# Stage C of a two-layer trunk: exponent rows read from memory, and the output projection in one piece after a chunk's own products

**Trace summary.** How to read it: one execution, slowest core, us unless ns; L and a number is a source line. 1 busy time by engine, 2 the same in 40 slices (tenths; PEclk the granted TensorE clock), 3 DMA queues, 4 the chain that set the end, 5 groups by cost and what they waited for, 6 DMA issues and landing times.

```text
span 2321.6 us, 36705 instructions
## 1 busy us (share of the span) xinstructions
PE 2206.4 (95%) x12020; PEld 1861.9 (80%) x12020; DVE 1409.7 (61%) x1660; ACT 854.9 (37%) x1460; POOL 959.0 (41%) x677
## 2 busy tenths in 40 slices
PE   6999979989999999999979999899899999999998
PEld 6988868878788877888779888688787888778887
DVE  4137854347777777676550378533477777776764
ACT  4134342235666642121151343422356666421210
POOL 4235522122555454554342355221225555554542
PEclk9999988989999999999979999899899999999999
DMA  6322332223677788877342223323237777888763
GB/s 252 104 73 72 102 111 78 95 82 109 231 242 241 242 299 321 315 273 267 150 139 95 73 72 105 107 78 95 82 117 241 243 242 242 301 328 319 271 269 141
DMA packets 225228, 418.93 MB, mean 180 GB/s; under 512 B 24664, under 2 KB 166616, under 8 KB 216800
## 3 DMA queue, kind: packets, MB, share of 16 engines
q1 hardware_dynamic: 209888, 394.47, 48.0%
q10 hardware_dynamic: 15232, 23.16, 2.8%
HBM read 264.40 MB, written 157.37 MB: 182 GB/s over the span
## 4 chain that ended last, share of the span: by engine, by line
PE 57%; issue 24%; POOL 13%; DVE 2%; ACT 1%; SPq 1%; ACTq 0%; POOLq 0%; DMA 0%; DVEq 0%
PE ps L1193 29%; PE ps L1503 20%; POOL w1s L1145 9%; POOL w2s L1149 3%; PE ps L1288 1%; POOL w1s L1139 1%; PE ps L1364 1%; PE ps L1358 1%; PE ps L1387 1%; PE ps L1388 1%; PE ps L1316 1%; PE ps L1303 1%; PE ps L1360 1%; PE ps L1395 0%; PE ps L1278 0%
## 5 line engine op out<-in xcount | busy, mean ns | idle before, releaser
L1503 PE MATMUL ps<-w2s,uk 128*128 128x512 f32 x2688 | 616.8, 391 | 7.5 <-DVE uf L2014 2.9
L1503 PEld LDWEIGHTS ps<-w2s,uk 128*128 128x128 f32 x2688 | 503.8, 188 | 120.4 <-issue 6.0
L1978 DVE TENSOR_TENSOR xs<-ps,xs 128x1024 f32<-128x1024 f32 x208 | 253.3, 1221 | 178.2 <-PE ps L1503 174.4
L1455 PE MATMUL ps<-hT,w1s 128*128 128x512 f32 x1344 | 319.5, 393 | 11.4 <-DVE uf L1940 4.2
L1455 PEld LDWEIGHTS ps<-hT,w1s 128*128 128x128 f32 x1344 | 251.2, 189 | 74.8 <-DVE uf L1940 17.1
L1149 POOL TENSOR_TENSOR w2s<-raw,w2s 128x1024 fp32r<-128x1024 f32 x64 | 181.8, 2862 | 182.0 <-ACT w2s L964 182.0
L1145 POOL TENSOR_TENSOR w1s<-rawf,w1s 128x512 fp32r<-128x512 f32 x112 | 166.6, 1497 | 200.0 <-ACT w1s L863 200.0
L1193 PE MATMUL ps<-hT,whi 128*128 128x512 f32 x768 | 245.7, 401 | 0.0
L1193 PE MATMUL ps<-whi,hT 128*128 128x258 f32 x1280 | 240.9, 288 | 2.0 <-DVE hT L1549 1.4
L1455 PE MATMUL ps<-tT,w1s 128*128 128x512 f32 x1008 | 237.4, 389 | 0.0
L1455 PEld LDWEIGHTS ps<-tT,w1s 128*128 128x128 f32 x1008 | 189.0, 188 | 39.6 <-DVE uf L1948 0.4
(11 more groups left out here) (215 smaller groups left out, 3397.4 us busy)
## 6 DMA issues: line engine op xcount, KB each, us to landing
uk<-uD SPq DMA_DIRECT2D x64, 1024.0 KB, 8.9
raw<-in_wstream SPq DMA_DIRECT2D x104, 512.0 KB, 5.6
uk<-uD SPq DMA_DIRECT2D x64, 768.0 KB, 8.2
rawf<-in_wstream SPq DMA_DIRECT2D x64, 512.0 KB, 4.2
uD<-uh SPq DMA_DIRECT2D x64, 512.0 KB, 5.2
uD<-uf SPq DMA_DIRECT2D x64, 512.0 KB, 5.4
uD<-uh SPq DMA_DIRECT2D x64, 384.0 KB, 4.2
uD<-uf SPq DMA_DIRECT2D x64, 384.0 KB, 5.2
```

The source lines that it names most:

```text
L1455: mm = pe.matmul(ps[:, bank, :], w, x[:, k, :], start=(first and k == 0 and i == 0), stop=(k == 3 and i == 2), skip_group_check=True)
L1503: mm = pe.matmul(ps[:, bank + tp, :], u, w2s[r][:, w, k, :], start=(r in (1, 2, 5) and k == 0 and i == 0), stop=(k == 1 and i == 2), skip_ ...
L1978: V.tensor_tensor(y, ps[:, bank:bank + 2, :], y, ALU.add).then_inc(y_acc, 1)
```

**Starting point.**

| what | value |
|---|---|
| median of 3 runs | 2320.63 us (2317.66 to 2322.2) |
| profiled execution, its own time | 2323.35 us |
| span of the profile | 2321.6 us |
| PE busy | 2206.4 us, 95% |
| PEld (weight loads of PE) | 1861.9 us, 80% |
| DVE busy | 1409.7 us, 61% |
| ACT busy | 854.9 us, 37% |
| POOL busy | 959.0 us, 41% |
| stage C of the first layer | from about 327.5 us |
| stage C of the second layer | its last `c_ht` at 1641.47 us |

**Reference program.**

```python
Dm = b[..., :, None] - b[..., None, :] + log_i[..., None, :]
Dm = jnp.where(causal, Dm, -jnp.inf)
m_t = jnp.maximum(inter, jnp.max(Dm, axis=-1))
Wd = jnp.exp(Dm - m_t[..., None]) * jnp.einsum('bhctd,bhcsd->bhcts', qc, kc)
s_inter = jnp.exp(inter - m_t)
num = s_inter[..., None] * jnp.einsum('bhctk,bhckv->bhctv', qc, C_prev) + jnp.einsum('bhcts,bhcsv->bhctv', Wd, vc)
h = num / jnp.maximum(jnp.abs(den), jnp.exp(-m_t))[..., None]
...
hm = _rmsnorm(hm, mlstm_norm_g) * jax.nn.sigmoid(mo)
x = x + jnp.concatenate([hm, ha], axis=-1) @ w_out[l]
```

**Change tried.** The two rows are stored to memory at the end of stage A and read back, spread over 128 partitions, into two pairs of buffers (`mgB`, `erB`) that lie where `Mneg` and `eRow` were. GpSimd adds the mask. TensorE's nine spreading products are gone. ScalarE makes the exponentials of a chunk one chunk ahead. TensorE does the numerator and the state product before any projection, and then both halves of the projection of the chunk before. The projection takes the attention's blocks (4 to 7) ahead of the mLSTM's (0 to 3), and the weights are loaded in that order (`ROW`); the first attention part is done in chunk 0. The residual is added in two halves.

```diff
+        ROW = (4, 5, 6, 7, 0, 1, 2, 3)
...
+                sp.dma_start(rowD[0], Mneg[:]).then_inc(r_st, 16)
...
+                sp.dma_start(rowD[1], eRow[:]).then_inc(r_st, 16)
...
+                def load_rows(i, p):
+
+                    sp.dma_start(mgB[p][:], rowD[0, :, bass.ds(i * P, P)].partition_broadcast(P)).then_inc(c_rin[p], 16)
+                    sp.dma_start(erB[p][:], rowD[1, :, bass.ds(i * P, P)].partition_broadcast(P)).then_inc(c_rin[p], 16)
...
                     for h in range(MH):
-                        e = nc.scalar.activation(pc[:, h, :], ps[:, SB, h * P:(h + 1) * P], ACT.Exp,
+                        e = nc.scalar.activation(pc[:, h, :], mgB[p][:, h, :], ACT.Exp,
                                                  bias=aN[:, bass.ds(i * MH + h, 1)])
...
+                with act.Fori(1, NT // 2 - 1) as j:
+                    squares(j, 0); decays(j, 1, False); mix_hi(j, 0); square_x(j, 0)
+                    squares(j, 1); decays(j + 1, 0, False); mix_hi(j, 1); square_x(j, 1)
...
+                def masked(j, p):
+
+                    pool.wait_ge(c_rin[p], (l * 4 + j) * 32 + 32)
+                    nc.gpsimd.tensor_tensor(mgB[p][:], mgB[p][:], maskf[:].unsqueeze(1).to_broadcast([P, MH, P]), ALU.add).then_inc(c_msk, 1)
...
+                def project(T, p, n, att_part, mix_part):
+
+                    if att_part:
                         pe.wait_ge(c_al, T + 1)
-                        pe.wait_ge(c_x, T + 1)
...
+                        pe.wait_ge(c_x, T * 2 + (n + 1))
+                    for part, ks in ((att_part, range(4, KT)), (mix_part, range(0, 4))):
+                        if not part:
+                            continue
+                        if ks[0] == 0:
+                            pe.wait_ge(c_mh, T + 1)
+                            pe.wait_ge(c_ml, T + 1)
+                        for k in ks:
+                            w = slice(n * 512, (n + 1) * 512)
+                            for a, b in ((mxh, woh), (mxh, wol), (mxl, woh)):
+                                mm = pe.matmul(ps[:, G + n, :], a[p][:, k, :], b[:, k, w],
+                                               start=(k == 4 and a is mxh and b is woh), stop=(k == 3 and a is mxl))
...
-                    pe.matmul(ps[:, SB, :], identb[:], maskb[:].unsqueeze(1).to_broadcast([P, MH, P]), start=True, stop=False)
-                    for h in range(MH):
-                        pe.matmul(ps[:, SB, h * P:(h + 1) * P], sel[:, h * P:(h + 1) * P], Mneg[:, bass.ds(i * P, P)], start=False, stop=(h == MH - 1))
-                    for h in range(MH):
-                        mm = pe.matmul(ps[:, SB + 1, h * P:(h + 1) * P], sel[:, h * P:(h + 1) * P], eRow[:, bass.ds(i * P, P)], start=True, stop=True)
-                    mm.then_inc(c_bc, 1)
...
-                    if not first:
-                        project(T - 1, 1 - p, 0)
...
                     mm.then_inc(c_kv, 1)
-                    if not first:
-                        project(T - 1, 1 - p, 1)
+                    if first:
+                        pe.wait_ge(w_lo, l * U + (UA + UB + RING + 2))
+                        pe.wait_ge(c_wl, l * 4 + 2)
+                        project(T, p, 0, True, False)
+                    else:
+
+                        if second:
+                            project(T - 1, 1 - p, 1, True, False)
+                            pe.wait_ge(w_lo, l * U + (UA + UB + RING + 4))
+                            pe.wait_ge(c_wl, l * 4 + 4)
+                        project(T - 1, 1 - p, 0, not second, True)
+                        project(T - 1, 1 - p, 1, not second, True)
                     pe.wait_ge(c_hn, T + 1)
...
                     if first:
                         V.tensor_copy(kTs[:], qkT[:, i, MH:2 * MH, :]).then_inc(c_ks, 1)
-                        lo_out(2); lo_out(3)
...
-                    V.tensor_tensor(qe[:], ps[:, SB + 1, :].rearrange("p (h c) -> p h c", c=P), qkT[:, i, 0:MH, :], ALU.mult).then_inc(c_qe, 1)
+                    V.tensor_tensor(qe[:], erB[p][:], qkT[:, i, 0:MH, :], ALU.mult).then_inc(c_qe, 1)
...
+                    if first:
+                        lo_out(2); lo_out(3)
...
-                        residual(l, j, p)
+                        residual(l, j, p, 0)
+                        residual(l, j, p, 1)
```

More of the change, by code:

```diff
@@ L65, in trunk_kernel @@
         tri = fixed("tri", [P, P], F32)
-        identb = fixed("identb", [P, P], BF16)
-        maskb = fixed("maskb", [P, P], BF16)
+        maskf = fixed("maskf", [P, P], F32)
         half = fixed("half", [P, NT], F32)
@@ L89, in trunk_kernel @@
         sel = keep("sel", [MH, MH * P], F32)
+        rows_at = keep.at
         Mneg = keep("Mneg", [MH, S], F32)
         eRow = keep("eRow", [MH, S], F32)
+        rb = Region(rows_at)
+        mgB = [rb(f"mgB{b}", [P, MH, P], F32) for b in range(2)]
+        erB = [rb(f"erB{b}", [P, MH, P], F32) for b in range(2)]
+        assert rb.at <= keep.at
         bN = keep("bN", [P, NT * MH], F32)
@@ L218, in trunk_kernel @@
         zD = nc.dram_tensor("zD", [NT, P, ZW], F32, kind="Internal").ap()
+        rowD = nc.dram_tensor("rowD", [2, MH, S], F32, kind="Internal").ap()
         gD = nc.dram_tensor("gD", [MH, P, S], F32, kind="Internal").ap()
@@ L267, in trunk_kernel @@
         c_xt = [sem(f"c_xt{b}") for b in range(2)]
[L268 to L273, removed]
+        c_one, c_wl = sem("c_one"), sem("c_wl")
+        r_st, c_msk = sem("r_st"), sem("c_msk")
+        c_rin = [sem(f"c_rin{b}") for b in range(2)]
+        c_st, c_kt, c_ks, c_p, c_qe, c_wd, c_kw, c_scl = [sem(f"c_{n}") for n in ("st", "kt", "ks", "p", "qe", "wd", "kw", "scl")]
+        c_num, c_kv, c_up, c_den, c_sq, c_rs, c_hn = [
+            sem(f"c_{n}") for n in ("num", "kv", "up", "den", "sq", "rs", "hn")]
         c_ht, c_mix, c_mh, c_ml, c_op, c_x, c_ah, c_al = [sem(f"c_{n}") for n in ("ht", "mix", "mh", "ml", "op", "x", "ah", "al")]
@@ L333, in _ @@
             sp.dma_start(ident[:], consts[0]).then_inc(s_const, 16)
-            sp.dma_start(zst[0][:, 0:P], consts[2]).then_inc(s_const, 16)
+            sp.dma_start(maskf[:], consts[2]).then_inc(s_const, 16)
             sp.dma_start(tri[:], consts[1]).then_inc(s_const, 16)
@@ L344, in unit @@
                 sp.wait_ge(w_lo, l * U + (n + 1))
-                sp.dma_start(raw[slot][:, 0:D], wstream[l, n - UA]).then_inc(s_raw[slot], 16)
+                k = n - (UA + UB)
+                at = n - UA if k < 0 else UB + ROW[k]
+                sp.dma_start(raw[slot][:, 0:D], wstream[l, at]).then_inc(s_raw[slot], 16)
             with sp.Fori(0, DEPTH) as l:
@@ L369, in _ @@
                 sp.wait_ge(s_spill, l * (32 * NT) + 16 * NT)
+                alone(sp)
+                sp.wait_ge(a_neg, l + 1)
+                alone(sp)
+                sp.dma_start(rowD[0], Mneg[:]).then_inc(r_st, 16)
+                sp.wait_ge(a_eR, l + 1)
+                alone(sp)
+                sp.dma_start(rowD[1], eRow[:]).then_inc(r_st, 16)
                 barrier(sp, p_sp, (p_pe, p_act, p_dve, p_pool), l * PHASES + 1)
@@ L411, in _ @@
                 load_v(1, 1, False)
+                def load_rows(i, p):
+                    sp.dma_start(mgB[p][:], rowD[0, :, bass.ds(i * P, P)].partition_broadcast(P)).then_inc(c_rin[p], 16)
+                    sp.dma_start(erB[p][:], rowD[1, :, bass.ds(i * P, P)].partition_broadcast(P)).then_inc(c_rin[p], 16)
+                sp.wait_ge(r_st, (l + 1) * 32)
+                alone(sp)
+                load_rows(0, 0); load_rows(1, 1)
                 with sp.Fori(0, MH - 1) as j:
@@ L415, in _, with load_kv @@
                 barrier(sp, p_sp, (p_pe, p_act, p_dve, p_pool), l * PHASES + 2)
-                def load_c(j, p, first):
+                def load_kv(j, p, first):
                     i = j * 2 + p
@@ L422, in load_c @@
                         sp.wait_ge(c_kv, l * NT + (i - 1))
-                        sp.wait_ge(c_mix, l * NT + (i - 1))
+                        alone(sp)
+                        load_rows(i, p)
                         sp.wait_ge(c_al, l * NT + (i - 1))
@@ L428, in load_c, with load_gx @@
                     sp.dma_start(att[p][:], aD[i].rearrange("p (h d) -> p h d", h=MH)).then_inc(c_in[p], 16)
+                def load_gx(j, p, first):
+                    i = j * 2 + p
                     if first and p == 0:
@@ L431, in load_c @@
                             sp.wait_ge(b_go[b], (l + 1) * 64 + 1)
+                        alone(sp)
+                    if not first:
+                        sp.wait_ge(c_mix, l * NT + (i - 1))
+                        alone(sp)
                     sp.dma_start(gst[p][:], gD[:, :, bass.ds(i * P, P)].rearrange("h p t -> p h t")
-                                 ).then_inc(c_in[p], 16)
+                                 ).then_inc(c_xt[p], 16)
                     if not first:
-                        sp.wait_ge(c_x, l * NT + i)
+                        sp.wait_ge(c_x, l * (2 * NT) + i * 2)
```

(125 more changed lines are left out.)

20 lines of the change are left out of this document (10 added, 10 removed).

**Effect.** Change in run time: +0.32%.

| what | before | changed |
|---|---|---|
| median (18 runs each) | 2322.44 us | 2329.48 us |
| range | 2317.43 to 2324.17 us | 2324.38 to 2337.61 us |
| ratio to before, 95% interval | | 1.0032 (1.0025 to 1.0040) |
| span of the profiled execution | 2321.6 us | 2328.7 us |

What follows compares the result with a forecast made beforehand. In steady chunks of stage C TensorE was taken as never idle, so only its own time counted. 2320.6 + 4 (steady chunks) - 6 (starts) - 6 (ends), with about 1 us for row stores, gave near 2313.5 us, range 2298 to 2331 us.

Steps and rivals of the forecast that it cites:

- the way to a slower time that was named: Steady chunks of stage C: new gap lowers TensorE's clock, 1.8 us lost per chunk, about 2335 us; slower by over 0.2%: 0.24.
- The spreading products leave and their 2.3 us come back as idle time: Steady chunks of stage C: uncovered VectorE chain makes each 0.2 to 0.5 us longer, 4 us in all.
- The start of stage C gains 3 us in each layer: Start of stage C: TensorE's 5.4 us wait for `wd` goes, less a delayed normalisation; 3 us gained a layer.
- The last projection starts on the attention's blocks: End of stage C: attention products cover most of the 3.3 us until `mxl`, last residual halves; 3 us gained a layer.
- About 1 us outside stage C, for the row stores: Before the barrier: storing the rows to memory costs about 1 us.

Runs made afterwards that it cites:

- the kernel with only one wait a chunk: The changed kernel with the first half of the projection put back and the mask behind the norm's scaling; 2294.48 us, ratio 0.9882.

**Why the prediction was wrong.**

The forecast was 2313.5 us and faster; 2329.5 us was measured, slower by 0.32%. That this lies inside the stated range, 2298 to 2331 us, does not speak for the mechanism: the way to a slower time that was named, a lower clock, is not what happened.

The main cause of the outcome: in a steady chunk of stage C TensorE, which had not waited at all, now stands idle for 3.3 us. The work taken from it is 1.7 us at the full clock (18.0 to 16.3 us), and the clock gives back another 0.5 us on average. So a steady chunk, 18.8 us on average before, takes 19.8 to 20.0 us. Twelve such chunks cost 13.3 us, which takes back all that the ends of the stage gain, 12.0 us; the rest of the loss, 5.9 us, lies outside the stage.

The chunk is held by two limits nearly equal in length, and the change brought both. One is the loop of the row loads: TensorE's transpose, the residual, the load of x, the next rows behind it in SyncE's queue, 10 to 11 us until they land, the mask, and only behind the mask the scaling of the norm that the next transpose needs; 19 us in the trace. The other is VectorE's chain from that transpose to the numerator (`mixf` from that transpose, the copy `kTs` of K, the residual, and the numerator's inputs `qe` and `wd`), which the first half of the projection used to cover. With that half put back in its place alone the kernel took 2322.0 us, with the mask behind the scaling alone 2329.5 us by its median and about 2327 us by its ratio, and with both 2294.5 us. Either alone gives back 0 to 7.5 us; both together give 35 us.

- *The spreading products leave and their 2.3 us come back as idle time, so a steady chunk gets 0.2 to 0.5 us longer, 4 us in all.* This is the step that failed: 13.3 us. VectorE's chain in the open was rightly named as a cost, but the sum took 2.6 us of idle time a chunk for 2.3 us less work, and the traces show 3.3 us of idle time for 1.7 us less work. Four things were missed. First, the loop was put at nothing: the rows were counted as there when needed. That they share a queue with a load that waits for the residual, and that their mask stands ahead of the norm's scaling on GpSimd, was in the diff and was not followed. TensorE waits 8.4 us for the loop in the twelve chunks, and moving the residual 4 us later made the kernel 34 us slower (2363.9 us), which shows that loop at work. Second, the copy of `kTs` was taken at 0.42 us; in six of the twelve chunks it takes 0.58 to 1.20 us, because the attention's subtraction on GpSimd now falls on it, and TensorE waits up to 2.0 us for it and not 1.2. Third, the chain itself was taken from the kernel before, where it gave 4.4 us from the transpose to the numerator; it is 4.7 us where nothing disturbs it. Fourth, the work that goes is 1.7 us of busy time and not 2.3; in the kernel with only one wait a chunk it is 2.1 us (18.0 to 15.9), so it seems that the waits cut into the overlap of the products around them, which no run tests by itself.
- *The start of stage C gains 3 us in each layer, because the wait for `wd` behind VectorE's weight splits goes.* 3.4 and 1.4 us by the traces, 4.8 us of the 6. That wait (5.4 us in the first layer, only 2.8 us in the second) is gone, but a wait of 5.3 us for `qe` one chunk later stands in its place, and TensorE is idle longer in this stretch than before (15.0 us against 10.6 in the first layer). What made it shorter is that TensorE is busy 24.3 us there instead of 32.1, with fewer products and at a clock of 0.83 instead of 0.72. The number is nearly right, and the reason given is not.
- *The last projection starts on the attention's blocks while the mLSTM's last part is made, and the last residual is half as long: 3 us in each layer.* 3.6 us in each. Right: the wait of 2.8 us for `mxl`, the low part of the mLSTM's output, is gone, and a wait of 1.4 us for a residual stands there.
- *About 1 us outside stage C, for the row stores.* 5.9 us by the traces. The term left out the first row loads, at the head of stage B's queue: read late in stage B they gave 3.6 us back (2325.9 us), and stage C of the first layer then started 1.1 us later than before and not 2.2. The last stage D is 2.5 us longer in the trace of the changed kernel, and 0.8 to 3.0 us longer in the traces of its six edited versions; no run isolates that, and it stays open.
- *If it gets slower, then because the new gap lowers TensorE's clock in each chunk.* Not so. The granted clock of stage C rose, from 0.89 and 0.90 in the two layers to 0.95 and 0.94, and gave 5.6 us back in the twelve steady chunks. The price in that step, 1.8 us a chunk, was read from a stretch of the kernel before, which already paid such a loss in every other chunk (19.57 us instead of 18.0).

**What to carry to other kernels.**

When work leaves an engine for memory, follow the new transfer round its whole loop: what its issue waits for in its queue, how long it takes to land beside the others, and what stands behind it on the engine that takes it up. An operation whose input comes late belongs behind what is already ready on the same engine: here GpSimd did the mask first, though the scaling behind it had had its input for 8.5 us. Putting the mask behind it was worth 27.5 us once VectorE's chain was covered, and 0 to 3 us while it was not. And work that covered another engine's chain by mere position should be taken away only with something else in its place: the first half of the projection had covered that chain, and putting it back was worth over 30 us once the other limit was gone, and 7.5 us while it was not. Where two limits are nearly equal in length, taking away one shows little of what both cost.

**What the runs showed of the hardware.**

- Two loads of 256 KB that spread a row over 128 partitions took 8.1 and 11.0 us to land, and the three other loads of 256 KB issued behind them 9.1 to 10.1 us; these three took 4.2 to 4.9 us in the kernel before, which has no such loads (medians of 16).
- A VectorE copy of 128x512 float32 took 0.42 us alone and 1.20 us when GpSimd had begun a subtraction 0.36 us earlier.
- The clock did not follow idle time alone. The kernel before, with TensorE never idle in these chunks, was granted 0.91 in every other one; the fastest kernel (mask behind the scaling, first half of the projection put back), with 1.2 to 2.0 us of idle time in each, was granted 1.00 in all six of the first layer. With the mask behind the scaling alone TensorE waited 15.8 us in these six chunks and was granted 0.84 in two of them; in the changed kernel it waited 19.1 us and was granted 1.00 in five. What tells these cases apart was not tried.
- Where the loop of the row loads bounded the chunk, a lower clock cost nothing: with the first half of the projection put back alone, neighbouring chunks at 0.83 and 1.00 took 19.96 and 20.13 us.
